# Inverting the RWKV-7 chunk triangles: 32x32 diagonal blocks by forward substitution on GpSimd, the last two doublings on TensorE

**Profiler page.** How to read it: one execution, slowest core, us unless ns; L and a number is a source line. 1 busy time by engine, 2 the same in 40 slices (tenths; PEclk the granted TensorE clock), 3 DMA queues, 4 the chain that set the end, 5 groups by cost and what they waited for, 6 DMA issues and landing times.

```text
span 1343.3 us, 20595 instructions
## 1 busy us (share of the span) xinstructions
PE 1237.5 (92%) x8796; PEld 1085.7 (81%) x8796; DVE 581.7 (43%) x948; ACT 388.5 (29%) x707; POOL 197.8 (15%) x268
## 2 busy tenths in 40 slices
PE   5899999899879889999999959899999999999697
PEld 4898899543755568788879739799999999999596
DVE  3757760523156764343434293533232332222533
ACT  3433430312235652121212221432222221111531
POOL 8776520610000010030003000000000000000000
PEclk8898988999657998879978679899999999999899
DMA  7323362410070010000000102132222222233011
GB/s 202 90 70 99 125 185 68 141 52 0 0 220 1 1 46 1 1 1 1 1 1 1 37 0 80 62 95 94 92 83 85 89 94 87 88 104 102 32 63 65
DMA packets 82143, 89.34 MB, mean 67 GB/s; under 512 B 13182, under 2 KB 76868, under 8 KB 80644
## 3 DMA queue, kind: packets, MB, share of 16 engines
q1 hardware_dynamic: 74832, 65.12, 16.1%
q0 software_dynamic: 5872, 16.49, 3.9%
q10 hardware_dynamic: 1348, 6.42, 1.2%
HBM read 78.72 MB, written 11.37 MB: 67 GB/s over the span
## 4 chain that ended last, share of the span: by engine, by line
PE 82%; DVE 12%; ACT 2%; issue 1%; POOL 1%; DMA 1%; ACTq 0%; DVEq 0%; POOLq 0%
PE psum L749 41%; PE psum L891 6%; PE psum L697 4%; PE psum L1159 3%; PE psum L1152 3%; PE psum L782 3%; PE psum L1135 3%; PE psum L795 2%; PE psum L728 2%; PE psum L1103 2%; PE psum L1001 1%; PE psum L1204 1%; PE psum L1202 1%; PE psum L1047 1%; PE psum L988 1%
## 5 line engine op out<-in xcount | busy, mean ns | idle before, releaser
L749 PE MATMUL psum<-x_hi,w_hi 128*128 128x260 f32 x960 | 273.8, 285 | 13.0 <-DVE x_lo L1777 7.2
L749 PE MATMUL psum<-x_lo,w_hi 128*128 128x260 f32 x960 | 273.6, 285 | 0.0
L749 PE MATMUL psum<-x_hi,w_lo 128*128 128x260 f32 x960 | 272.6, 284 | 0.0
L749 PEld LDWEIGHTS psum<-x_hi,w_hi 128*128 128x128 f32 x960 | 182.3, 190 | 14.0 <-DVE x_lo L1777 7.6
L749 PEld LDWEIGHTS psum<-x_hi,w_lo 128*128 128x128 f32 x960 | 182.6, 190 | 0.0
L749 PEld LDWEIGHTS psum<-x_lo,w_hi 128*128 128x128 f32 x960 | 182.5, 190 | 0.1
L1770 DVE TENSOR_TENSOR w_lo<-ring,w_hi 128x2048 fp32r<-128x2048 f32 (+1 forms) x42 | 94.1, 2240 | 188.0 <-ACT w_hi L1329 188.0
L1329 ACT ACTIVATE w_hi<-ring 128x2048 fp32r<-128x2048 f32 (+1 forms) x42 | 78.4, 1867 | 118.3 <-PE psum L749 118.3
L749 PE MATMUL psum<-act_hi,w_hi 128*128 128x260 f32 x352 | 99.5, 283 | 0.0
L749 PE MATMUL psum<-act_hi,w_lo 128*128 128x260 f32 x352 | 99.5, 283 | 0.0
L749 PE MATMUL psum<-act_lo,w_hi 128*128 128x260 f32 x352 | 99.3, 282 | 0.0
(11 more groups left out here) (382 smaller groups left out, 2303.6 us busy)
## 6 DMA issues: line engine op xcount, KB each, us to landing
ring<-in_w_gate SPq DMA_DIRECT2D x11, 1024.0 KB, 5.4
ring<-in_w_up SPq DMA_DIRECT2D x11, 1024.0 KB, 5.2
ring<-in_w_down SPq DMA_DIRECT2D x8, 1024.0 KB, 5.0
ring<-in_w_in SPq DMA_DIRECT2D x14, 512.0 KB, 5.2
rwkv_factors<-arena ACTq DMA_DIRECT2D x4, 1024.0 KB, 7.6
ring<-in_cmp_w SPq DMA_DIRECT2D x4, 1024.0 KB, 5.6
arena<-rwkv_factors SPq DMA_DIRECT2D x4, 1024.0 KB, 8.1
ring<-in_w_ple_gate SPq DMA_DIRECT2D x4, 1024.0 KB, 5.0
```

The lines of the kernel that those rows point to most:

```text
L749: mm(pss[h][:, 0:hi - lo], w[:, k, j * P:(j + 1) * P], x[:, k0 + k, lo:hi], start=(start and k == 0 and i == 0), stop=(stop and last))\
```

**Starting point.**

| | us |
|---|---|
| median of 3 runs | 1333.9 (1333.75 to 1334.63) |
| the profiled execution: its own time | 1344.98 |
| its span, first to last instruction | 1343.3 |
| PE busy | 1237.5 (92%) |
| DVE busy | 581.7 (43%) |
| ACT busy | 388.5 (29%) |
| POOL busy | 197.8 (15%) |
| mean granted TensorE clock | 0.906 of full speed |

**Computes.**

```python
def step(S, inp):
    r_t, w_t, k_t, v_t, a_t, b_t = inp
    sa = jnp.einsum('bhij,bhj->bhi', S, a_t)
    S = S * w_t[:, :, None, :] + sa[..., None] * b_t[:, :, None, :] + v_t[..., None] * k_t[:, :, None, :]
    return S, jnp.einsum('bhij,bhj->bhi', S, r_t)
S, y = lax.scan(step, wkv0, ...)      # 512 steps, 8 heads
```

**Patch.** The levels 2, 4, 8 and 16 go away. The inverses of the 32x32 diagonal blocks, 4 in each of the 32 triangles (8 heads, 4 chunks), hence 128 in all, are computed ahead, each on one partition of GpSimd, and brought into the diagonal blocks of T and of its transpose by DMA. The two doublings of 32 and 64 are left.

```diff
-LEVELS = (2, 4, 8, 16, 32, 64)
+LEVELS = (32, 64)
+SB = 32
-        level = sb("level", [P, 7, P]); level1T = sb("level1T", [P, P])
+        level = sb("level", [P, 1, P])
-        UNITS_OF = {2: (0, 1), 4: (2, 3), 8: (4,), 16: (5,), 32: (6,), 64: (7,)}
+        UNITS_OF = {32: (0, 1, 2, 3), 64: (4, 5, 6, 7)}
 # TensorE, projection: after xr_chunk(6), kv_chunk(1), q_chunk(0), q_chunk(1) for f = 0..3
+            def diagonal_blocks(f):
+                eng.wait_ge(*at(f"tmf{f}"))
+                for i in range(2):
+                    ps = open_(f"lb{f}{i}")
+                    lo = i * HD
+                    for c in range(QT):
+                        mm(ps[:, c * P:(c + 1) * P], ARs[lo:lo + HD, 0, c, 0:P], BHs[lo:lo + HD, 0, c * P:(c + 1) * P], start=True, stop=True)
 # VectorE, factors_made(f), f > 0: also waits for lb{f-1}1; lo_of_chunk(q, 1) now before factors_made(3)
 # ScalarE: after decays(1), kv_rows(1), the gates, the q copies for f = 0..3
+            def keep_blocks(f):
+                for i in range(2):
+                    eng.wait_ge(*at(f"lb{f}{i}"))
+                    h = f // 2 * 4 + i * 2 + f % 2
+                    for b in range(P // SB):
+                        rows = slice(b * SB, (b + 1) * SB)
+                        eng.activation(diag_l[rows, h, :, :], bank(f"lb{f}{i}")...[rows, :, rows], ACT.Copy)
 # ScalarE: order now hi_of_chunk(q, 1), gates, keep_blocks(2), store_factors(3), q copies, keep_blocks(3)
+            for b in range(P // SB):
+                eng.dma_start(scratch_l[b].rearrange("h i j -> i h j"), diag_l[b * SB:(b + 1) * SB, ...])
 # GpSimd, after its last attention DMA
+            eng.wait_ge(*at("od")); eng.wait_ge(*at("l_stored")); eng.wait_ge(*at("kTs"))
+            eng.dma_start(sub_l, scratch_l)             # one 32x32 block in each partition
+            eng.memset(sub_t, 0.0)                      # then its diagonal to 1
+            for j in range(SB - 1):
+                low, n = SB - 1 - j, j + 1
+                outer = sub_x[:, 0:low * n].rearrange("p (i k) -> p i k", k=n)
+                eng.wait_ge(*pl.latest())
+                eng.tensor_tensor(outer, sub_l[:, n:SB, j:j + 1].to_broadcast([P, low, n]), sub_t[:, j:j + 1, 0:n].to_broadcast([P, low, n]), ALU.mult)
+                eng.wait_ge(*pl.latest())
+                eng.tensor_tensor(sub_t[:, n:SB, 0:n], sub_t[:, n:SB, 0:n], outer, ALU.add)
+            eng.tensor_copy(sub_tt, sub_t.rearrange("p i j -> p j i"))
+            # two DMAs to scratch_t: point T_stored
+            def clear_T(c):
+                if c >= 2:
+                    eng.wait_ge(*at(f"u{c - 2}"))
+                for x in (Ts[c % 2], TTs[c % 2]):
+                    eng.memset(x, 0.0)                  # point Tz{c}
 # clear_T(0), clear_T(1) at the start of the RWKV stage ahead of its DMAs;
 # clear_T(2 + h) in the decode loop, h = 0, 1, after sa_sum{h}, that is after chunk 0 and after chunk 2
 # SyncE
+            def block_inverses(c):
+                eng.wait_ge(*at(f"Tz{c}"))
+                for w, into in ((0, Ts[c % 2]), (1, TTs[c % 2])):
+                    for b in range(P // SB):
+                        rows = slice(b * SB, (b + 1) * SB)
+                        eng.dma_start(into[rows, ...][:, :, rows], scratch_t[w, b]...[c])     # point T_in{c}
 # block_inverses(0), (1) at (wo, 0) after the wait for T_stored; (2), (3) ahead of (wo, 3)
 # TensorE and VectorE, RWKV stage
-            def chunk_l(c): ...         def start_t(c): ...         def start_tt(c): ...
-                        eng.wait_ge(*at(f"Ts{c}{hg}_{n // 2}"))
+                        eng.wait_ge(*at(f"T_in{c}" if n == LEVELS[0] else f"Ts{c}{hg}_{n // 2}"))
 # rows_of_tokens(0, c + 1) now in level 32, (1, c + 1) and (2, c + 1) in level 64; T and its transpose in two buffers by turns
```

More of the change, by code:

```diff
@@ L190, in build @@
         kT = new(2 * T).rearrange("p (v n) -> p v n", v=2)
+        over_at = new.at
         over = Place(new.at)
@@ L209, in build @@
         sst = new(XRC, 9)
+        xlast = Place(new.at - XF * 9)(XF * 9).rearrange("p (f n) -> p f n", f=XF)
         spare = oT[:, 4:8, :].rearrange("p f n -> p (f n)")
@@ L217, in build @@
         pcs = pbuf[0:64, 2, 0:P]
+        sub = Place(over_at + 2048)
+        sub_l, sub_t, sub_tt = (sub(SB * SB).rearrange("p (i j) -> p i j", i=SB) for _ in range(3))
+        assert sub.at <= cache_at
+        sub_x = Place(kn_at)(SB * SB // 4)
         tmp = [early(NT) for _ in range(9)]
@@ L365, in _ @@
                             .then_inc(sem("load_f"), sp.landed("load_f", "factors"))
+                    eng.wait_ge(*at("T_stored"))
+                    block_inverses(0)
+                    block_inverses(1)
                 dst, key, mark = slot(c), f"ring{i % NSLOT}", ("got", c)
@@ L588, in _ @@
             eng.wait_ge(*at("stored_att"))
+            clear_T(0)
+            clear_T(1)
             eng.dma_start(g2w, a["g2"][0])\
@@ L835, in _ @@
             xr_chunk(6)
+            diagonal_blocks(0)
             head_sums("bs", 1, 1)
@@ L840, in _ @@
             kv_chunk(1)
+            diagonal_blocks(1)
             head_sums("bs", 1, 2)
@@ L846, in _ @@
             q_chunk(0)
+            diagonal_blocks(2)
             head_sums("bs", 1, 3)
             q_chunk(1)
+            diagonal_blocks(3)
             eng.wait_ge(*at("prep3"))
@@ L1401, in kk_norms @@
                         .then_inc(ac.done, ac.tick(("free", f"kks{f}h{h}"), f"kkn{f}"))
+            def keep_blocks(f):
[4 more added lines that the diff above has]
+                        rows = slice(b * SB, (b + 1) * SB)
+                        eng.activation(diag_l[rows, h, :, :], bank(f"lb{f}{i}").rearrange("p (c j) -> p c j", c=QT)[rows, :, rows], ACT.Copy)\
+                            .then_inc(ac.done, ac.tick(("free", f"lb{f}{i}"), "diag_l"))
             def store_factors(f):
@@ L1639, in _ @@
             for c in range(QT):
+                Tsb, TTsb = Ts[c % 2], TTs[c % 2]
                 for n in LEVELS:
-                    if n in (8, 16, 32) and c + 1 < QT:
-                        rows_of_tokens((8, 16, 32).index(n), c + 1)
+                    for w in range(3):
+                        if c + 1 < QT and (w > 0) == (n == LEVELS[1]):
+                            rows_of_tokens(w, c + 1)
                     for hg in range(2):
@@ L2197, in chunk_products @@
                     .then_inc(v_.done, v_.tick(("free", f"{name}{c}{hg}{i}")))
[L2199 to L2219, removed]
-                    tt4 = TTsb[:, hg, :].rearrange("p (h n) -> p h n", h=4)
-                    tt(tt4, tt4, four(ident[:, :]), ALU.add)\
-                        .then_inc(v_.done, v_.tick(f"TTs{c}{hg}_1"))
             for unit in range(8):
                 chunk_products(0, unit)
-            start_t(0)
-            start_tt(0)
             for c in range(QT):
@@ L2247, in _ @@
                         eng.wait_ge(*at(f"X{c}{hg}_{n}"))
-                        tt(blocks(Xs[:, hg, :], n, 0), blocks(bank(f"X{c}{hg}_{n}"), n, 0), mask(level[:, 1 + i, :], n, 0), ALU.mult)\
+                        tt(blocks(Xs[:, hg, :], n, 0), blocks(bank(f"X{c}{hg}_{n}"), n, 0), mask(*((blk[:, :], n, 1) if i else (level[:, 0, :], n, 0))), ALU.mult)\
                             .then_inc(v_.done, v_.tick(f"Xs{c}{hg}_{n}", ("free", f"X{c}{hg}_{n}")))
```

100 lines of the change are left out of this document (59 added, 41 removed).

**Estimate beforehand.** TensorE was taken to bound the kernel (82% of what ended last). Removing 103.2 us and adding 30.4 gave net 72.8 us, so 1262 us from a median of 1333.9; range 1243 to 1290.

**Outcome.** Change in run time: -5.5%.

| | median of the runs | runs | profiled execution | its span | its mean clock |
|---|---|---|---|---|---|
| before | 1334.27 us (1333.75 to 1338.8) | 4 | 1344.98 us | 1343.3 us | 0.906 |
| after | 1263.83 us (1256.04 to 1264.38) | 4 | 1256.04 us | 1254.3 us | 0.900 |

The changed kernel takes 0.9452 of the time of before, with a 95% interval of 0.9416 to 0.9487. The forecast was 1262 us, in a range of 1243 to 1290, so the direction, the size and the range came out right. The steps did not all do so. In the profiled executions the difference is 88.9 us, while the forecast had 72.8. The medians differ by 70.4 us.

What follows compares the result with a forecast made beforehand.

Steps and rivals of the forecast that it cites:

- the price of a middle level is the right one: RWKV doublings: each of the 16 removed levels priced at 5.36 us, 85.8 us in all, level 2 included.
- Rival 4: RWKV stage: the two doublings left stall under thinner cover, 1 us a level, 8 in all, 1270 us; chance within forecast's 0.60.
- Chunk 3's first wait: RWKV chunk 3: first X waits 11.0 us for clearing, issuing and landing of its blocks; bounds 8 to 18.
- Up to the first X: Attention's end to chunk 0's first X: 3.9 us removed with `chunk_l`, 1.5 added for chunk 0's blocks, net -2.4.
- Blocks in the projections: Projections: four times 8 calls at 2.3 us, the first hidden, 6.9 us; +9.9 with the ScalarE wait.
- The wait for ScalarE: Projections: `q_chunk(1)` waits for q copies queued behind ScalarE's store of the factors, taken as 3 us, bounds 0 to 5.
- Substitution: GpSimd beside attention: 62 instructions take 48 us, from 382 to 430, hidden with 25 to 50 us to spare.
- the 8 ns a row: GpSimd's substitution: short rows cost at most 8 ns each, adding 7.9 us.
- Rival 3: GpSimd's substitution ends too late for the RWKV stage; at 3.10 us an instruction the time is 1351 us; chance 0.05.
- Attention: Attention stage: VectorE's scaling waits for GpSimd at SBUF, adding 8 us, a third of the 22 us bound.
- Rival 2: Attention pays in full for GpSimd, 22 us instead of 8, plus 8 for the low clock: 1284 us; chance 0.20.
- rival 1: RWKV chunk tails: all at full clock give 18.6 us less, 1243; a fourth slow tail costs 6; fast side's chance 0.15.

Runs made afterwards that it cites:

- a9_after: The changed kernel run again as a control, with no edit; its two control sets measured 1257.7 us and 1264.06 us.

**Why the prediction was right, and where it was not.**

**Levels.** The step "the price of a middle level is the right one" failed, by 7 us: it left out a wait. In the kernel before, the first masks of each chunk were late (TensorE's timeline, one row for a chunk):

```profile
509.70 2.05 PE L1152 MATMUL psum<-arena 128*128 128x128 f32 x8 [0.46 <-DVE arena L2252]
579.50 2.05 PE L1152 MATMUL psum<-arena 128*128 128x128 f32 x8 [1.04 <-DVE arena L2252]
642.70 1.13 PE L1152 MATMUL psum<-arena 128*128 128x128 f32 x8 [2.41 <-DVE arena L2252]
711.64 2.05 PE L1152 MATMUL psum<-arena 128*128 128x128 f32 x8 [3.05 <-DVE arena L2252]
```

Together 7.0 us, and 4 x 5.36 + 3.05 = 24.5 is the 24.6 of chunk 3. Level 32 did take level 2's form, but not its wait. In chunks 0 to 2 it now has four units of the next chunk's products between X and the first use of the masks, where level 2 had two, and TensorE goes on without a wait (changed kernel, chunk 1):

```profile
553.47 1.90 PE L1194 MATMUL psum<-diag_l,arena 128*128 128x64 f32 x16
555.30 2.67 PE L1175 MATMUL psum<-arena 64*128 64x256 f32 x16
557.90 1.16 PE L1212 MATMUL psum<-arena 128*128 128x128 f32 x8
```

In chunk 3 it had the wait for the DMA as cover. The added level, which has no units, waits 5.9 us again, and chunk 3 without its long wait shows 2.9: that makes the cover shown, not argued. In part the masks were late for a reason that can be read in the earlier trace rows: VectorE's L2252 is held while GpSimd works on the decode state, 1.67 us where its shortest is 0.43. Chunk 0, beside which GpSimd does nothing, has the shortest wait, 0.46. No run took GpSimd's work away to test this. Rival 4 looked at the same place and had the wrong sign. My error was to price a first level by its instructions and not by TensorE's wait row of that line.

**Chunk 3's first wait.** 9.36 us for a forecast of 11.0. SyncE issues the eight loads in 3.7 us, 0.47 each, where I had 4.8, and they land in 1.8 to 1.9 us, where I had 2.3:

```profile
636.23 1.78 SPq L371 DMA_DIRECT2D diag_l<-sub_t  x4
638.06 1.93 SPq L371 DMA_DIRECT2D arena<-sub_t  x4
```

With the waits apart the chunks had 97.0 + 9.4 = 106.4 us removed for a forecast of 99.3; in the sum the masks' 7.0 is the difference. Chunk by chunk it comes out less evenly, since the clock moved between them: with the masks 26.4, 27.0, 28.4 and 24.5 us were to go, and 28.9, 26.7, 25.9 and 24.9 went. In chunk 1 the low clock stood in the first level before (0.63 from 573 to 590, tail 11.2) and in the tail after (0.98 in the levels, tail 16.8).

**Up to the first X.** 1.2 us less for 2.4. The blocks cost nothing here and 0 to 2.8 us in the other profiles, for 1.5. The products ahead of X took 5.7 us for 4.9 and waited 2.4 for VectorE, where it was 1.7 before. The clock was 0.70 in them here and 1.00 before; in `a9_after`, at 1.00, they took 4.9 again. That VectorE's copies met GpSimd's clearing may be the reason of the second; no run shows it by itself.

**Blocks in the projections.** +9.4 for +9.9, but put together wrongly: a call of eight costs 1.64, not 2.3, and the first one was not hidden, since TensorE still waits 4.3 us behind it for VectorE (4.7 before). The wait for ScalarE was 3.3 for 3, by the mechanism that was forecast.

**Substitution.** 37.8 us for 48, from 389 instead of 382, since the load took 8.7 us beside the factors. An instruction of 128x256 took 0.65 or 0.73 us, where 0.2 and 1.66 ns for an element give 0.62: the 8 ns a row that I added for short rows were not there. Rival 3 had no chance at these prices.

**Attention.** 8 was the forecast, 3.8 is what the waits show. In the profiles the stage is only 0.5 us longer, but the clock was 0.81 in it instead of 0.77; in the second profile of the changed kernel, at 0.78, it is 3.9 us longer. Rival 2 is out. The Trainium skill, SBUF — State Buffer, section "Who interferes with whom", lets the engine that comes second at the shared port pair wait for the whole instruction of the other. The trace agrees: the scaling beside GpSimd's copy took 1.33 us for 0.33 and ended 0.08 us behind it. With the substitution's short instructions no more than 4 us in 38 got to TensorE.

**Clock.** Here the sum was wrong by method: it took the difference of a profiled execution over to the median, and that does not hold. The profile of before was one of its longer executions (clock 0.906, 0.912 on average), that of after one of its shorter ones (0.900 for 0.893 in the three others). The profile's 88.9 us missed 16 us of the forecast on the side of gain (7.5 attention, 7.0 masks, 1.6 in chunk 3's wait), and the typical run's lower clock took 12.5 (by the lines above) to 18.5 (88.9 - 70.4, first set) back. The forecast of 1262 stands so near the median because these two cancel, and that is luck: no step of the prediction says so. Of rival 1 both directions are in the profiles: the fourth slow tail in the first, at 1256 us, and two fast tails in the last, at 1245. All tails fast, its case of 1243, was not seen.

**What to carry to other kernels.**

Work that is a chain of small steps on the bounding engine can go to an idle one even when that one is slow, as long as the steps are counted against the stage that hides them; here 38 us had room for some 115, an estimate from the run with four times the work. Price a removed step together with the waits behind its first use, by the bounding engine's wait rows, since a step that takes its place may be covered by other work. The price of work for an idle GpSimd is VectorE's instructions that grow beside it, so look at those on the chain. When the granted clock of runs differs, compare them at equal clock and by stage before believing a difference of 1%.

**What was not expected of the hardware.**

The scatter of the shorter kernel (1245 to 1267 us) is wider than that of the one before (1333 to 1348), and time and granted clock go together to about 1 us: 9 us for each 0.01. Which of the two comes first no run here tells. After the change the RWKV stage had a mean clock of 0.75, which is half of it at 1.2 GHz, though the stage's waits are few; which chunk's tail falls into a slow stretch differs from run to run of the same program.
